# The sample tokens' step of a recurrent layer: a stage of its own, or pieces in two other stages

## The edit

rwkv_sample is gone. The turns of the six vectors and the stores of their rows stand in rwkv_prepare, in one more pair of PSUM banks and at the end in the banks of nsum. The state and the rows are read in rwkv_chunks. The update of the state is cut there: GpSimd makes S w + v k in four quarters, two behind each of the first two tiles' masks; VectorE makes the rest in halves, in beside_solve (between its copy of R1 and its copy of U) and behind_state (behind X). y is no longer the product of the new state with r: it is S (w r) - (b r) sa + (k r) v, so it comes before the new state. The turn of y back into lanes ends the chunk stage. The removed function and a few declarations are left out of the diff.

```diff
...
             for c in range(0, KC, 2):
                 sync.wait_ge(sg["bonus_ready"].sem, sg["bonus_ready"].at(c + 2))
                 sync.dma_start(io["s_bonus"][:, c:c + 2], bonus[:, c:c + 2]).then_inc(stored.sem, 16)
+            for n, i in enumerate((R, V, K, KK, W_, B)):
+                sync.wait_ge(tok_ready.sem, tok_ready.at(n + 1))
+                sync.dma_start(io["s_vec"][:, i], tok[:, i]).then_inc(spilled.sem, 16)
             sync.wait_ge(stored.sem, stored.at(16 * KC // 2))
+            sync.wait_ge(spilled.sem, spilled.at(16 * 6))
+        def turn(pe, x, out):
+            for c in range(KC):
+                mm = pe.transpose(out[0:NB, c // 4, (c % 4) * P:(c % 4 + 1) * P], x[:, c, SEQ:T], core.ident[:, :])
+            mm.then_inc(tr_ready.sem, 1)
         @block.tensor
         def _(pe):
+            turn(pe, r, pt)
             pe.wait_ge(const_in.sem, const_in.at(64))
...
+            pe.wait_ge(tok_ready.sem, tok_ready.at(1))
+            turn(pe, v, pt)
             pe.wait_ge(sg["inv_ready"].sem, sg["inv_ready"].at(1))
             for c in range(KC):
                 if c >= 2:
...
                                    start=True, stop=True)
                 mm.then_inc(sg["bc_ready"].sem, 1)
             pe.wait_ge(sg["kkn_ready"].sem, sg["kkn_ready"].at(KC))
+            for n, x in ((2, k), (3, kk)):
+                pe.wait_ge(tok_ready.sem, tok_ready.at(n))
+                if n == 2:
+                    pe.wait_ge(k_final.sem, k_final.at(1))
+                turn(pe, x, pt)
             for c in range(KC):
                 pe.wait_ge(sg["rk_ready"].sem, sg["rk_ready"].at(c + 1))
                 if c >= 2:
...
                     mm = pe.matmul(dot[c % 2][:, half, 0:HALF], blk[:, :], rk[c % 2][:, half * HALF:(half + 1) * HALF],
                                    start=True, stop=True)
                 mm.then_inc(sg["dot_ready"].sem, 1)
+            pe.wait_ge(tok_ready.sem, tok_ready.at(4))
+            pe.wait_ge(sg["exp_ready"].sem, sg["exp_ready"].at(KC))
+            turn(pe, s, pt)
+            pe.wait_ge(sg["norm_ready"].sem, sg["norm_ready"].at(1))
+            pe.wait_ge(b_final.sem, b_final.at(KC))
+            turn(pe, a, nsum)
         @block.scalar
...
                 act.activation(sq[c % 2][:, :], kk[:, c, :], ACT.Square).then_inc(sg["kksq_ready"].sem, 1)
             act.wait_ge(sg["nsum_ready"].sem, sg["nsum_ready"].at(KC))
             act.activation(halves(inv[:, :]), nsum[:, :, 0:HALF], ACT.Sqrt).then_inc(sg["norm_ready"].sem, 1)
+            def token_rows(n, i, src):
+                act.wait_ge(tr_ready.sem, tr_ready.at(n + 1))
+                act.activation(tok[:, i, :].rearrange("b (a x) -> b a x", a=2), src[0:NB, :, :], ACT.Copy
+                               ).then_inc(tok_ready.sem, 1)
+            token_rows(0, R, pt)
+            token_rows(1, V, pt)
             for c in range(KC):
                 u = c % 2
+                if c == 2:
+                    token_rows(2, K, pt)
+                    token_rows(3, KK, pt)
                 act.wait_ge(sg["cs_ready"].sem, sg["cs_ready"].at(c + 1))
                 act.wait_ge(sg["dcs_ready"].sem, sg["dcs_ready"].at(c + 1))
                 if c >= 2:
...
                 act.activation(s[:, c, SEQ:T], s[:, c, SEQ:T], ACT.Exp, scale=-DECAY).then_inc(sg["exp_ready"].sem, 1)
+            token_rows(4, W_, pt)
+            token_rows(5, B, nsum)
         @block.vector
...
                                              ALU.subtract, ALU.mult))
                 ins = dve.scalar_tensor_tensor(out=k[:, c, :], in0=t_[:, :], scalar=1.0, in1=k[:, c, :],
                                                op0=ALU.add, op1=ALU.mult)
-            chain.link(ins)
+            ins.then_inc(k_final.sem, 1)
+            dve.wait_ge(k_final.sem, k_final.at(1))
...
                     dve.wait_ge(sg["dot_ready"].sem, sg["dot_ready"].at(c - 1))
                 dve.scalar_tensor_tensor(out=rk[u][:, :], in0=r[:, c, :], scalar=par[:, MIX.index("r_k"), c:c + 1],
                                          in1=k[:, c, :], op0=ALU.mult, op1=ALU.mult).then_inc(sg["rk_ready"].sem, 1)
-                chain.link(dve.tensor_tensor(a[:, c, :], a[:, c, :], kk[:, c, :], ALU.mult))
+                dve.tensor_tensor(a[:, c, :], a[:, c, :], kk[:, c, :], ALU.mult).then_inc(b_final.sem, 1)
...
         X = [sb(f"X{u}", [P, HP, HD]) for u in range(2)]
         Lm = [sb(f"Lm{u}", [P, HU, CH]) for u in range(NLM)]
         Ms = [sb(f"Ms{u}", [P, HU, CH]) for u in range(2)]
+        vec = sb("vec", [P, 6, HD])
+        S, SW = sb("S", [P, HD, HD]), sb("SW", [P, HD, HD])
+        tmp, vk = sb("tmp", [P, S_HALF, HD]), sb("vk", [P, S_PART, HD])
+        sa, ys, wr, dots = sb("sa", [P, HD]), sb("ys", [P, HD]), sb("wr", [P, 3, HD]), sb("dots", [P, 2])
+        ytok = sb("ytok", [NB, D])
         bank = ps("bank", [P, 8, 512])
-        A_BANK, U_BANK, X_BANK, Y_BANK = 6, 0, 2, 3
+        A_BANK, U_BANK, X_BANK, Y_BANK, BACK_BANK = 6, 0, 2, 3, 5
...
         def unit(out):
             return out.rearrange("p (e n) -> p e n", e=HU)
+        def row(x, n):
+            return x.rearrange("p (o j) -> p o j", o=1).broadcast_to([P, n, HD])
+        def column(x, n):
+            return x.rearrange("p (i o) -> p i o", o=1).broadcast_to([P, n, HD])
         @block.sync
         def _(sync):
             sync.dma_start(mask[:], io["c_mask4"]).then_inc(const_in.sem, 16)
             sync.dma_start(level[:], io["c_level"]).then_inc(const_in.sem, 16)
+            sync.dma_start(S[:], io["rwkv_state"]).then_inc(state_in.sem, 16)
+            for n in range(NB):
+                sync.dma_start(vec[NH * n:NH * (n + 1)], io["s_vec"][n].rearrange("a (h d) -> h a d", d=HD)
+                               ).then_inc(vec_in.sem, 16)
+            sync.wait_ge(y_ready.sem, y_ready.at(1))
+            sync.dma_start(io["s_y"].rearrange("b (h d) -> (b h) d", d=HD), ys[:]).then_inc(y_out.sem, 16)
+            sync.wait_ge(y_out.sem, y_out.at(16))
+            sync.dma_start(ytok[:], io["s_y"]).then_inc(y_in.sem, 16)
+            sync.wait_ge(s_ready.sem, s_ready.at(2))
+            sync.dma_start(io["wkv_sample"], SW[:]).then_inc(stored.sem, 16)
             sync.wait_ge(*at("x_done", NCH))
             sync.dma_start(io["wkv_prompt"], X[NCH % 2][:]).then_inc(stored.sem, 16)
-            sync.wait_ge(stored.sem, stored.at(16))
+            sync.wait_ge(stored.sem, stored.at(32))
         @block.gpsimd
         def _(pool):
+            def sample_state(i):
+                part = slice(S_PART * i, S_PART * (i + 1))
+                if i == 0:
+                    pool.wait_ge(state_in.sem, state_in.at(16))
+                    pool.wait_ge(vec_in.sem, vec_in.at(16 * NB))
+                else:
+                    pool.wait_ge(sw_ready.sem, sw_ready.at(i))
+                pool.tensor_tensor(SW[:, part], S[:, part], row(vec[:, W, :], S_PART), ALU.mult)
+                pool.tensor_tensor(vk[:], column(vec[:, V, part], S_PART), row(vec[:, K, :], S_PART), ALU.mult
+                                   ).then_inc(vk_ready.sem, 1)
+                pool.wait_ge(vk_ready.sem, vk_ready.at(i + 1))
+                pool.tensor_tensor(SW[:, part], SW[:, part], vk[:], ALU.add).then_inc(sw_ready.sem, 1)
             pool.memset(X[0][:], 0.0).then_inc(sg["zero"].sem, 1)
             pool.wait_ge(const_in.sem, const_in.at(32))
...
                     pool.tensor_tensor(Lm[n % NLM][:], LT[:, HU * u:HU * (u + 1), :],
                                        level[:, lv:lv + 1, :].broadcast_to([P, HU, CH]), ALU.mult
                                        ).then_inc(sg["ltm"].sem, 1)
+                if t < 2:
+                    sample_state(2 * t)
+                    sample_state(2 * t + 1)
         @block.tensor
...
                         pe.matmul(o, Vt[half(q), head(h)], MK[half(q), h, :], start=False, stop=False)
                         mm = pe.matmul(o, U[half(q), head(h)], MB[half(q), h, :], start=False, stop=(p == HP - 1))
                     mm.then_inc(sg["y"].sem, 1)
+            pe.wait_ge(y_in.sem, y_in.at(16))
+            for c in range(KC):
+                mm = pe.transpose(bank[:, BACK_BANK, c * NB:(c + 1) * NB], ytok[:, c * P:(c + 1) * P],
+                                  core.ident[0:NB, 0:NB])
+            mm.then_inc(back_ready.sem, 1)
         @block.scalar
         def _(act):
...
         @block.vector
         def _(dve):
+            chain = Chain(core, dve, "dve_chain")
+            def prepared():
+                dve.wait_ge(state_in.sem, state_in.at(16))
+                dve.wait_ge(vec_in.sem, vec_in.at(16 * NB))
+                dve.tensor_tensor(wr[:, 0, :], vec[:, W, :], vec[:, R, :], ALU.mult)
+                dve.tensor_tensor(wr[:, 1, :], vec[:, B, :], vec[:, R, :], ALU.mult)
+                chain.link(dve.tensor_tensor(wr[:, 2, :], vec[:, K, :], vec[:, R, :], ALU.mult))
```

(81 more changed lines are left out.)

## The program it belongs to

```python
    kk = heads(k * k_k)
    kk = kk / jnp.maximum(jnp.sqrt(jnp.sum(kk * kk, axis=-1, keepdims=True)), 1e-12)
    k = heads(k * (1.0 + (a - 1.0) * k_a))
    a = heads(a)

    def step(S, inp):
        r_t, w_t, k_t, v_t, kk_t, a_t = inp
        sa = jnp.einsum('bhij,bhj->bhi', S, -kk_t)
        S = S * w_t[:, :, None, :] + sa[..., None] * (kk_t * a_t)[:, :, None, :] + v_t[..., None] * k_t[:, :, None, :]
        return S, jnp.einsum('bhij,bhj->bhi', S, r_t)
```

## Where the time went without the edit

| | |
|---|---|
| time, median of 3 (lowest to highest) | 4404.5 us (4402.3 to 4407.4) |
| span of the profiled execution (the rows are of this one; it is one execution, not the median) | 4396.4 us |
| busy over the whole span: TensorE, VectorE, ScalarE, GpSimd | 87%, 37%, 27%, 20% |
| from 1613 to 1679 us (66 us): TensorE busy, VectorE busy, GpSimd busy | 8.64, 41.97, 24.24 us |
| from 1691 to 1723 us (32 us): TensorE busy, VectorE busy, GpSimd busy | 30.57, 16.78, 14.84 us |
| from 1723 to 1749 us (26 us): TensorE busy, VectorE busy, GpSimd busy | 23.86, 4.14, 0.00 us |

### Its profile

One profiled execution on the slowest core, in us unless ns is written; L12 is line 12 of the kernel. 1 busy time (PEld: TensorE's weight loads), 2 busy tenths in 40 slices (PEclk: granted clock), 3 DMA queues, 4 the chain that ended last, 5 costly groups with the idle time before them and its releaser, 6 DMA issues. The chain is left out here.

```text
span 4396.4 us, 83683 instructions
## 1 busy us (share of the span) xinstructions
PE 3804.6 (87%) x34068; PEld 3371.7 (77%) x34068; DVE 1645.6 (37%) x2510; ACT 1207.5 (27%) x1997; POOL 885.3 (20%) x720
## 2 busy tenths in 40 slices
PE   8788997699979936987999887999888979849999
PEld 7753785599978726877999856999876468639999
DVE  3586002233330275434332584332366700113332
ACT  3354112133210211222331243331234511113321
POOL 0334000033210012213331001332031410003330
PEclk9779998799989957988999998999987989969999
DMA  4201554422322110011222301223330056452222
GB/s 148 111 3 40 193 191 161 152 86 91 99 74 72 53 42 25 3 55 60 91 94 92 83 31 53 91 91 97 111 138 5 1 188 195 157 178 82 91 97 85
DMA packets 177115, 407.89 MB, mean 93 GB/s; under 512 B 38674, under 2 KB 95092, under 8 KB 175724
## 3 DMA queue, kind: packets, MB, share of 16 engines
q1 hardware_dynamic: 158388, 375.65, 25.7%
q10 hardware_dynamic: 13824, 16.78, 1.2%
q0 software_dynamic: 4672, 12.18, 0.8%
HBM read 387.89 MB, written 33.39 MB: 96 GB/s over the span
## 5 line engine op out<-in xcount | busy, mean ns | idle before, releaser
L252 PE MATMUL acc<-h_hi,ffn_w_lo 128*128 128x260 f32 x2816 | 800.1, 284 | 23.0 <-DVE ffn_w_lo L236 23.0
L252 PE MATMUL acc<-h_lo,ffn_w_hi 128*128 128x260 f32 x2816 | 802.9, 285 | 0.0
L252 PE MATMUL acc<-h_hi,ffn_w_hi 128*128 128x260 f32 x2816 | 799.1, 284 | 0.0
L231 ACT ACTIVATE ffn_w_hi<-ffn_w_raw 128x1024 fp32r<-128x1024 f32 (+1 forms) x240 | 275.1, 1146 | 1032.1 <-PE acc L252 1032.1
L252 PEld LDWEIGHTS acc<-h_hi,ffn_w_lo 128*128 128x128 f32 x2816 | 536.4, 190 | 25.6 <-DVE ffn_w_lo L236 25.6
L252 PEld LDWEIGHTS acc<-h_hi,ffn_w_hi 128*128 128x128 f32 x2816 | 535.3, 190 | 0.0
L252 PEld LDWEIGHTS acc<-h_lo,ffn_w_hi 128*128 128x128 f32 x2816 | 533.5, 189 | 0.0
L2536 PE MATMUL bh<-pages,cmp_w 128*128 128x256 f32 x2048 | 459.1, 384 | 47.8 <-DMA pages<-in_cache_kT 47.8
L236 DVE TENSOR_TENSOR ffn_w_lo<-ffn_w_raw,ffn_w_hi 128x1024 fp32r<-128x1024 f32 (+1 forms) x240 | 347.7, 1449 | 408.1 <-ACT ffn_w_hi L231 408.1
L2536 PEld LDWEIGHTS bh<-pages,cmp_w 128*128 128x128 f32 x2048 | 388.3, 192 | 110.5 <-DMA pages<-in_cache_kT 48.7
L252 PE MATMUL acc<-gu_lo,ffn_w_hi 128*128 128x260 f32 x1408 | 399.3, 284 | 0.0
(11 more groups left out here) (481 smaller groups left out, 6807.5 us busy)
## 6 DMA issues: line engine op xcount, KB each, us to landing
pages<-in_cache_kT SPq DMA_DIRECT2D x240, 384.0 KB, 3.8
ffn_w_raw<-in_w_gu SPq DMA_DIRECT2D x176, 512.0 KB, 3.4
ffn_w_raw<-in_w_down SPq DMA_DIRECT2D x64, 704.0 KB, 4.0
out_win_sample<-in_cache_win SPq DMA_DIRECT2D x2, 8176.0 KB
w<-in_rwkv_rkv SPq DMA_DIRECT2D x24, 512.0 KB, 3.2
conv_w_raw<-in_conv_w SPq DMA_DIRECT2D x24, 512.0 KB, 3.4
oT<-in_nsa_w_in SPq DMA_DIRECT2D x8, 1304.0 KB, 6.3
nsa_w_raw<-in_nsa_w_in SPq DMA_DIRECT2D x8, 1304.0 KB
```

Of the source, the lines that this page charges most:

```text
L231: act.activation(self.hi[u][:, 0:kn, 0:width], self.raw[u][:, 0:kn, 0:width], ACT.Copy).then_inc(self.hi_ready.sem, 1)
L252: mm = pe.matmul(out[:, a, 0:HALF], w[u][:, k, :], h[:, k0 + k, cols], start=(first and k == 0 and i == 0), stop=(last and k == kn - 1 and ...
```

## A guess before measuring

Stages follow one another, and the sample stage stands alone on the path. 4404.5 - 65.9 (that stage) + 3 (preparation) + 5 (recurrence) + 1 (last turn and copy) = about 4347 us, range 4338 to 4358.

## On the chip

The kernel now needs 1.5% less time.

The changed kernel took 4340.8 us (median of 4 runs, 4334.3 to 4344.5) against 4403.8 us of the kernel before (4 runs, 4402.3 to 4407.4). The ratio is 0.9853 with a 95% interval of 0.9839 to 0.9867: 63 us less. The two profiled executions differ by less, 4396.4 - 4338.5 = 57.9 us. All executions scatter by several microseconds: seven more of the kernel before went from 4396.8 to 4408.2 us.

What follows compares the result with a forecast made beforehand.

Steps and rivals of the forecast that it cites:

- The sample tokens' step stood alone on the path for 65.9 us: Between preparation and chunk stage: the sample stage, with TensorE almost idle, goes entirely, -65.9 us.
- the pieces cost +5 us in the recurrence: Chunk stage: VectorE's pieces in gaps of the recurrence cost +5 us, a few more if each tiny product waits anew.
- VectorE's products from SBUF waiting for GpSimd's: First and third chunk: three tiny products and a half behind them, then another half, wait for GpSimd's quarters.
- priced at 2.8 us each: GpSimd in the chunk stage: its quarters take about 2.8 us each, a quarter of 11.22.
- Two halves behind a state: Chunk stage, before the next copy of R: two halves (4.3 us) just miss the gap of 4.26 us.
- the preparation gets 3 us longer: Preparation's end: the last two turns (decay and b) and their stores shift the tail by 2 to 3 us: +3.
- +1 us for the last turn and copy: End of the chunk stage: the turn back and the last copy cost +1 us.
- The low clock over the whole stage: Chunk stage: new waits spread the 0.71 clock over 230 us more, at most 94 us, about 4441 us; slower: 0.02.

## Review

### Why the prediction was right, and which of its terms were off

The forecast was 4347 us, 57 us less than 4404.5; measured were 4340.8 us, 63 us less than 4403.8. The range of 4338 to 4358 us held it.

**The main cause.** The sample tokens' step stood alone on the path for 65.9 us, in which TensorE had 8.6 us of work. The change makes that stage's work run beside the chunk stage and the preparation, and its time goes. This is shown from two sides: with the products left out of the chunk stage altogether the kernel took 4340.8 us, the same median as with them, and the three tiles of the chunk stage that hold the products took 0.06 to 0.50 us less with them than without, at the same granted clocks, so beside the chunks they are free; and with the same products at one place, 27.9 us behind one chunk, it took 4365.4 us, because TensorE then waited 21.1 us for the next tile's masks. With the turns and their store back in a stage of their own, it took 4351.2 us: 10 us of the gain are theirs, and some 53 us come from the products together with their reads and the way back of y.

**The forecast that the pieces cost +5 us in the recurrence: over-sized.** The forecast counted on VectorE's products from SBUF waiting for GpSimd's (three tiny ones and a half in the first chunk, a half in the third), and on each wait making the recurrence longer. The wait exists: two tiny products took 1.32 and 1.93 us where the third took 0.21, and both ended as an operation of GpSimd ended, so each of the two waited anew. The Trainium skill, page "SBUF — State Buffer", section "Who interferes with whom", says that a VectorE instruction with two inputs in SBUF contends with a GpSimd instruction that reads SBUF, and that one with at most one such input, outside the two-port modes, does not; the trace agrees, with 1.32 and 1.93 us for the former, and for the latter an unchanged 0.42 us for a subtraction that has one operand in PSUM and 2.27 us for a half that is a sum.

What failed was the step from there to a delay. First, no half waited. GpSimd's operations were priced at 2.8 us each, a quarter of a whole product of 11.22 us; the three of a quarter took 2.35, 1.90 and 2.35 us. The 11.22 us most likely held a wait of GpSimd's own: it began at 1645.22 us, VectorE's product before the one of 11.15 us ended at 1649.52 us, and 11.22 less these 4.3 us is 6.9 us, near four times 1.90. So the quarters of the first tile were done at 1669.15 us, 1.2 us before the first half of VectorE came; six operations of 2.8 us would have run 3.4 us longer, into that half. In the third chunk the half that ran beside GpSimd was a sum with one input in SBUF and took its 2.27 us; the next product came 2.0 us after GpSimd had ended. All halves took 2.27 to 2.29 us. Second, a late copy was counted as a late kernel. The copy of U came 0.75 us behind ScalarE's half, but TensorE takes ScalarE's eight heads first, and its products for the other eight began at 1668.36 us, 0.2 us after VectorE's copy had ended. TensorE's waits for U were 5.5 us in all with the pieces and 5.4 without; X came 6.72 us after R with them and 6.77 without. Two halves behind a state (4.6 us) made the next copy of R only 0.11 us late, and TensorE came to it 1.4 us after it had ended.

**The forecast that the preparation gets 3 us longer: nearly right, 3.9.** The four turns in its waits cost almost nothing: from its first transfer to the start of VectorE's last bonus product it took 84.2 us before and 84.3 after. The rest is the tail of stores, 6.8 us in place of 3.0. The forecast put it down to the last two vectors; in fact all six stores stood in SyncE's queue behind the last bonus store. With four of them issued earlier the tail was 4.2 us.

**The forecast of +1 us for the last turn and copy: not seen.** In the trace after, the copy ended at 1888.76 us, 1.05 us before the next stage began; the store of the prompt's state, issued at 1886.80 us, was all that was left to wait for. This holds where the last chunk runs fast: in the run with four stores issued earlier, whose last 4.1 us had a granted clock of 0.50, the copy ended at 1892.54 us and the next stage began 0.25 us later, so there the copy came last. With the products in one lump and with the turns in a stage of their own it also came last, by 0.26 and 0.25 us, at the same clock.

**What the sum left over.** By the traces the forecast of 57 us is almost what came (57.9), and that is in part luck: the +5 and +1 us that did not come stand against 3.3 us in the chunk stage and 0.7 us in unchanged code that the forecast did not have. The chunk stage is 3.3 us longer in the trace, with its products and also without them (272.06 and 272.04 us against 268.73), so that part is not the pieces. It stands in the fourth tile, which holds none of them: 58.01 us at a granted clock of 0.95 before, 62.39 us at 0.92 with the products, 61.74 us at 0.89 without. The start of the stage, where the loads are issued, took 6.11 us before and 6.12 after, and the end, with the last turn, 3.55 and 3.01, so neither made it longer. The longer tile stands beside a lower clock; why the clock fell there no run shows. The medians differ by 63 us, 5 us more than the traces. That fits the scatter of the executions (eleven of the kernel before took 4396.8 to 4408.2 us): where both were recorded the time is 1.9 us above the span (4340.4 and 4338.5 us), so the profiled execution of the kernel before, with a span of 4396.4 us, took an estimated 4398.3 us, 5.5 below the median. The low clock over the whole stage, which would have made the kernel slower, did not come: it was 0.91 before and after.

### What to carry to other kernels

A short step that stands alone between two long stages costs its whole time on the path, whatever its engines do in it; cut into pieces that about fit the waits of the stage behind, it can cost nothing that the traces show, and in one lump it cost its length less one wait (18.6 us of 27.9 here), and more beside a lower clock. Before a piece's delay is added to the sum, follow it to the engine that sets the end: a copy that is late by 0.75 us delayed nothing when its reader came to it later. A duration read beside another engine may hold a wait; price a part of it by what it does alone. And when stores are added to a stage, look where they stand in the queue: ready rows behind a loop of other stores waited for that loop.

### What the runs showed of the hardware that I had not expected

The chunk stage with the same instructions took 272.06 us at a mean granted clock of 0.91, 274.87 us at 0.88 in the kernel with a stage for the turns, and 280.28 us at 0.87 in the one with earlier stores, though nothing in the stage itself differs but the time at which it starts. By tile it is plainer: in all kernels but the one with the lump, each of the first three tiles took 64.2 to 64.8 us where the granted clock was 0.95, whether VectorE's and GpSimd's products stood in it or not, and 72.1 to 73.1 us where it was 0.83 or 0.84; the long tile was the second in the kernel before, and the first with the turns in their own stage and with the earlier stores. A difference of 8 us between two traces of one stage is thus no proof of a cause in the code. What did prove it were tiles compared at the same clock, and the waits, which agreed within 0.1 us with and without the products.
